# Output unit 1 multiplied by halves kept over finished queries, value sums a tile ahead, and a reordered prologue

### Which function is being tuned?

```python
hn = rmsnorm(x, ln_mix_pre)
q, k, v = split(hn @ w_qkv, 3)                    # 16 heads
z = q @ k.T * 64 ** -0.5                          # strictly causal
log_stay = where(before, log_sigmoid(-z), 0)
log_pass = cumsum(log_stay, reverse=True) - log_stay
a = where(before, exp(log_sigmoid(z) + log_pass), 0)
x = x + rmsnorm((a @ v) @ w_o, ln_mix_post)
g, u = split(rmsnorm(x, ln_ffn_pre) @ w_gu, 2)
out = x + rmsnorm((silu(g) * u) @ w_down, ln_ffn_post)
```

### What was edited?

Output unit 1 is split like unit 0 (`SPLIT_O` goes from 1 to 2): its high half is written over the queries of heads that are done, its low half over its raw unit. In a value block the side copy and the sum of tile t + 1 come ahead of the high and low half of tile t. In the prologue the third pair of token tiles is loaded and split in halves, the second value unit too, the last two query units have places of their own, and the first two query units are multiplied before the seventh column tile rather than between the fifth, sixth and seventh.

```diff
-SPLIT_O = 1
+SPLIT_O = 2
+V_PLACES = AHEAD + EARLY
+W_OQ = 8
@@ slot_of
-        return {0: S_SLOTS[0], 4: V_SLOTS[0], 6: V_SLOTS[1]}.get(UNITS[n][1])
+        return {0: S_SLOTS[0], 1: W_OQ, 4: V_SLOTS[0], 6: V_SLOTS[1]}.get(UNITS[n][1])
@@ raw_of
+    if UNITS[n][0] == "q" and UNITS[n][1] >= KT - 2:
+        return V_PLACES + UNITS[n][1] - (KT - 2)
     if n < FFN0:
-        return n % RAWS
+        return n % RAWS if n < INDEX["q", KT - 2] else (n - 2) % RAWS
@@ allocation: the places lie under V
+            raw_v = alloc(under_v, "raw_v", [P, 2, D])
@@ w_hi
+            if s == W_OQ:
+                return q_hi2[:, 1:5, :, :].rearrange("p a h c -> p (a h c)")
@@ x_piece
-            kt, toks = (2 * pair + j % 2, cols(j // 2)) if i < 8 else (i - 4, slice(0, SEQ))
+            kt, toks = (2 * pair + j % 2, cols(j // 2)) if i < 12 else (i - 6, slice(0, SEQ))
@@ sync: order of the loads
-            load_unit(INDEX["v", 0, 1])
-            load_x(2, every, x_pair[2])
+            load_values(2)
+            load_x(2, near, x_pair[2])
+            load_x(2, far, x_late[2])
+            load_values(3)
             load_unit(INDEX["q", 0])
+            load_unit(INDEX["q", 1])
             load_x(3, every, x_pair[3])
@@ ScalarE, value block
+            def copy_side(q, t):
+                if t == 0:
+                    act.wait_ge(k_lo, 4 * q + 2)
+                act.wait_ge(v_full, NT * q + t + 1)
+                nc.scalar.activation(v_side_copy(t), v_side(t), ACT.Copy).then_inc(v_moved, 1)
...
+                    copy_side(q, 0)
                     for t in range(NT):
+                        if t + 1 < NT:
+                            copy_side(q, t + 1)
                         v_high(q, t)
@@ ScalarE, prologue (VectorE's order answers to it)
             values_high(2)
-            tokens_high(8)
+            for i in range(8, 12):
+                tokens_high(i)
             values_high(3)
             square(3)
             split_hi(INDEX["q", 0])
-            tokens_high(9)
+            split_hi(INDEX["q", 1])
+            tokens_high(12)
             square(4)
-            split_hi(INDEX["q", 1])
-            tokens_high(10)
+            split_hi(INDEX["q", 2])
+            tokens_high(13)
             square(5)
-            split_hi(INDEX["q", 2])
-            tokens_high(11)
             square(6)
+            square(7)
             split_hi(INDEX["q", 3])
-            square(7)
@@ VectorE, value block
+            def add_side(q, t):
+                dve.wait_ge(v_moved, NT * (q - 1) + t + 1)
+                if t >= 2:
+                    dve.wait_ge(v_lo, NT * q + t - 1)
+                nc.vector.tensor_tensor(v_sum(t), v_main(t), v_side_copy(t), ALU.add).then_inc(v_added, 1)
...
+                    add_side(q, 0)
                     for t in range(NT):
+                        if t + 1 < NT:
+                            add_side(q, t + 1)
                         v_low(q, t)
@@ TensorE, prologue
-            for pair in range(2):
+            for pair in range(3):
                 for half in (range(0, 4), range(4, NT)):
                     for kt in range(2 * pair, 2 * pair + 2):
                         first_values(kt, half)
-            for kt in range(4, KT):
-                first_values(kt)
-                if kt < KT - 1:
-                    q_unit(kt - 4)
+            q_unit(0)
+            q_unit(1)
+            first_values(6)
+            q_unit(2)
+            first_values(7)
```

More of the change, by code:

```diff
@@ L151, in encoder_rows @@
         w_hi04, w_lo04 = w04[:, 0, :, :], w04[:, 1, :, :]
+        with ExitStack() as under_v:
+            alloc(under_v, "first_tiles", [P, 2 * D])
+            raw_v = alloc(under_v, "raw_v", [P, 2, D])
         V = alloc(ctx, "V", [P, NT, QUARTER // 2, 4, HD], F32R)
@@ L212, in encoder_rows @@
         x_pair = [sem(f"x_pair{i}") for i in range(KT // 2)]
-        x_late = [sem(f"x_late{i}") for i in range(2)]
+        x_late = [sem(f"x_late{i}") for i in range(3)]
         table_ready = sem("table_ready")
-        v_first = sem("v_first")
-        raw_in = [sem(f"raw_in{b}") for b in range(AHEAD + EARLY)]
+        v_begun = [sem(f"v_begun{u}") for u in range(V_UNITS)]
+        raw_in = [sem(f"raw_in{b}") for b in range(V_PLACES + 2)]
         gain_in = sem("gain_in")
@@ L297, in w_hi @@
             s = slot_of(n)
+            if s == W_OQ:
+                return q_hi2[:, 1:5, :, :].rearrange("p a h c -> p (a h c)")
             return w_hi04[:, s, :] if s < 4 else w_hi47[:, s - 4, :]
         def w_lo(n):
-            if n < FFN0:
+            if n < FFN0 and slot_of(n) != W_OQ:
                 return w_lo04[:, slot_of(n), :]
@@ L336, in raw_at @@
             b = raw_of(n)
+            if b >= V_PLACES:
+                return raw_v[:, b - V_PLACES, :]
             if b >= AHEAD:
@@ L357, in x_arrived @@
             pair = x_piece(i)[0] // 2
-            return (x_late[pair] if i < 8 and i % 4 >= 2 else x_pair[pair]), 16
+            return (x_late[pair] if i < 12 and i % 4 >= 2 else x_pair[pair]), 16
         def x_steps(kt, t):
-            return 4 * (kt // 2) + t // 4 * 2 + kt % 2 + 1 if kt < 4 else kt + 5
+            return 4 * (kt // 2) + t // 4 * 2 + kt % 2 + 1 if kt < 6 else kt + 7
         def v_cols(j):
@@ L422, in load_unit, with load_values @@
                     sp.wait_ge(*used(INDEX["v", VQ - 1, V_UNITS - 1]))
-                elif raw_of(n) >= AHEAD:
+                elif raw_of(n) >= AHEAD and raw_of(n) < V_PLACES:
                     sp.wait_ge(z_full, 2 * 10)
-                elif raw_of(n) >= RAWS + F_RAWS:
+                elif RAWS + F_RAWS <= raw_of(n) < V_PLACES:
                     slot = raw_of(n) - RAWS - F_RAWS
                     sp.wait_ge(*used(next(m for m in range(FFN0 - 1, -1, -1) if slot_of(m) == slot)))
-                elif raw_of(n) >= RAWS:
+                elif RAWS <= raw_of(n) < V_PLACES:
                     sp.wait_ge(k_full, 2 * PAIRS)
                 sp.dma_start(raw_at(n), units[n]).then_inc(raw_in[raw_of(n)], 16)
[L432 to L438, removed]
-            load_unit(INDEX["v", 0, 1])
-            load_x(2, every, x_pair[2])
+            def load_values(j):
+                sp.dma_start(raw[:, j // 2, v_cols(j)],
+                             units[j // 2, :, v_cols(j)]).then_inc(raw_in[j // 2] if j % 2 else v_begun[j // 2], 16)
+            near, far, every = slice(0, NT // 2), slice(NT // 2, NT), slice(0, NT)
+            load_x(0, near, x_pair[0])
+            load_values(0)
+            load_x(0, far, x_late[0])
+            load_values(1)
+            load_x(1, near, x_pair[1])
+            load_x(1, far, x_late[1])
+            load_values(2)
+            load_x(2, near, x_pair[2])
+            load_x(2, far, x_late[2])
+            load_values(3)
             load_unit(INDEX["q", 0])
+            load_unit(INDEX["q", 1])
             load_x(3, every, x_pair[3])
-            for n in range(INDEX["q", 1], INDEX["o", RAWS]):
+            for n in range(INDEX["q", 2], INDEX["o", RAWS]):
                 load_unit(n)
@@ L477, in values_high @@
                 n = INDEX["v", 0, j // 2]
-                act.wait_ge(*((v_first, 16) if j == 0 else (raw_in[raw_of(n)], 16)))
+                act.wait_ge(*((v_begun[j // 2], 16) if j % 2 == 0 else (raw_in[raw_of(n)], 16)))
                 last = nc.scalar.activation(w_hi(n)[:, v_cols(j)], raw_at(n)[:, v_cols(j)], ACT.Copy)
@@ L489, in square @@
                 act.wait_ge(x_pair[kt // 2], 16)
-                if kt < 4:
+                if kt < 6:
                     act.wait_ge(x_late[kt // 2], 16)
@@ L495, in square @@
                                      ACT.Square, scale=RMS_SCALE).then_inc(squared, 1)
+            def copy_side(q, t):
[3 more added lines that the diff above has]
+                nc.scalar.activation(v_side_copy(t), v_side(t), ACT.Copy).then_inc(v_moved, 1)
             def v_high(q, t):
-                act.wait_ge(v_full, NT * q + t + 1)
                 if q:
-                    if t == 0:
-                        act.wait_ge(k_lo, 4 * q + 2)
-                    nc.scalar.activation(v_side_copy(t), v_side(t), ACT.Copy).then_inc(v_moved, 1)
                     act.wait_ge(av_done, QUARTER * q)
                     act.wait_ge(*v_added_by(q, t))
+                else:
+                    act.wait_ge(v_full, t + 1)
                 nc.scalar.activation(v_parts(t)[0], v_bank(q, t), ACT.Copy, scale=rstd[:, t:t + 1]).then_inc(v_hi, 1)
@@ L544, in _ @@
             for t in range(6):
+                if t == NT // 2:
+                    act.wait_ge(*low_ready(INDEX["q", KT - 1]))
                 v_high(0, t)
@@ L610, in _ @@
                         heads_high()
+                    q = (e + 1) // QUARTER
+                    copy_side(q, 0)
                     for t in range(NT):
-                        q = (e + 1) // QUARTER
+                        if t + 1 < NT:
+                            copy_side(q, t + 1)
```

(20 more changed lines are left out.)

### Where does the old version spend its time?

One profiled execution on the slowest core, in us unless ns is written; L12 is line 12 of the kernel. 1 busy time (PEld: TensorE's weight loads), 2 busy tenths in 40 slices (PEclk: granted clock), 3 DMA queues, 4 the chain that ended last, 5 costly groups with the idle time before them and its releaser, 6 DMA issues.

```text
span 367.9 us, 5049 instructions; the slowest of 8 cores (365.7 to 367.9 us)
## 1 busy us (share of the span) xinstructions
PE 355.2 (97%) x1857; PEld 294.1 (80%) x1857; DVE 295.4 (80%) x432; ACT 221.5 (60%) x366; POOL 10.8 (3%) x20
## 2 busy tenths in 40 slices
PE   5889999999999999999999999999999999999993
PEld 2889988878888888888888888876678788888882
DVE  1599588799856889746899756789899999999993
ACT  3788474765244675244665244656689677777751
POOL 4000203000000000000000000000000000000000
PEclk9999999999999999999999999999999999999998
DMA  6985741013002111002011006759999999999801
GB/s 170 342 282 179 228 116 59 22 39 112 0 20 96 33 37 48 2 7 107 25 38 54 0 2 228 250 153 292 300 368 338 347 335 342 322 327 350 278 2 57
DMA packets 20520, 58.01 MB, mean 158 GB/s; under 512 B 2960, under 2 KB 7312, under 8 KB 20496
## 3 DMA queue, kind: packets, MB, share of 16 engines
q1 hardware_dynamic: 20208, 57.16, 47.6%
q10 hardware_dynamic: 288, 0.53, 0.4%
HBM read 57.16 MB, written 0.52 MB: 157 GB/s over the span
## 4 chain that ended last, share of the span: by engine, by line
PE 65%; issue 25%; DMA 4%; DVE 2%; SPq 1%; ACT 1%; POOL 0%; POOLq 0%; DVEq 0%
PE bank L1013 12%; PE bank L987 9%; PE bank L989 9%; PE bank L988 9%; PE bank L1015 5%; PE bank L1139 4%; DMA x_in<-in_xT 4%; PE bank L1127 4%; PE bank L1158 3%; PE bank L1113 2%; PE bank L1114 2%; PE bank L1029 1%; PE bank L1031 1%; PE bank L1030 1%; PE bank L1012 1%
## 5 line engine op out<-in xcount | busy, mean ns | idle before, releaser
L1013 PE MATMUL bank<-w,hnT_hi 128*128 128x512 f32 x192 | 68.1, 399 | 0.0
L987 PE MATMUL bank<-hnT_hi,w 128*128 128x512 f32 x128 | 50.9, 398 | 0.0
L989 PE MATMUL bank<-hnT_hi,w 128*128 128x512 f32 x128 | 50.0, 391 | 0.0
L988 PE MATMUL bank<-hnT_lo,w 128*128 128x512 f32 x128 | 49.9, 390 | 0.0
L1015 PE MATMUL bank<-w,hnT_lo 128*128 128x256 f32 x168 | 47.1, 280 | 0.0
L838 DVE TENSOR_TENSOR_SCAN stay<-stay,diag_one 128x512 f32<-128x512 f32 x32 | 40.0, 1252 | 8.0 <-ACT A L573 6.6
L1013 PEld LDWEIGHTS bank<-w,hnT_hi 128*128 128x128 f32 x192 | 35.3, 188 | 6.7
L565 ACT ACTIVATE kk<-k_tmp 64x512 fp32r<-64x512 f32 x32 | 20.2, 631 | 29.7 <-DVE k_tmp L765 29.5
L473 ACT ACTIVATE w<-raw 128x1024 fp32r<-128x1024 f32 x28 | 29.3, 1055 | 6.7 <-PE bank L989 4.6
L1015 PEld LDWEIGHTS bank<-w,hnT_lo 128*128 128x128 f32 x168 | 31.7, 189 | 0.7
L717 DVE TENSOR_TENSOR w<-raw,w 128x1024 fp32r<-128x1024 f32 x23 | 27.9, 1220 | 4.7 <-ACT w L473 4.7
(11 more groups left out here) (157 smaller groups left out, 797.9 us busy)
## 6 DMA issues: line engine op xcount, KB each, us to landing
raw<-in_units SPq DMA_DIRECT2D x39, 512.0 KB, 4.4
raw_f<-in_units SPq DMA_DIRECT2D x39, 512.0 KB, 12.9
raw_e<-in_units SPq DMA_DIRECT2D x14, 512.0 KB, 15.0
x_in<-in_xT SPq DMA_DIRECT2D x4, 512.0 KB, 10.6
x_in<-in_xT SPq DMA_DIRECT2D x2, 1024.0 KB, 14.1
raw_ahead<-in_units SPq DMA_DIRECT2D x2, 512.0 KB, 7.5
raw_h<-in_units SPq DMA_DIRECT2D x2, 512.0 KB, 6.5
raw<-in_units SPq DMA_DIRECT2D x2, 256.0 KB, 8.3
```

Source lines behind the costliest of these rows:

```text
L987: nc.tensor.matmul(dst, a_hi_, b_hi, start=start, stop=False)
L988: nc.tensor.matmul(dst, a_hi_, b_lo, start=False, stop=False)
L989: return nc.tensor.matmul(dst, a_lo_, b_hi, start=False, stop=stop)
L1013: mm = nc.tensor.matmul(both, hi, w04[:, :, slot_of(n), w], start=(kt == 0), stop=(kt == KT - 1))
```

### What were the times without the change?

| | before |
|---|---|
| median of 3 runs | 370.33 us |
| the profiled execution's own time | 369.73 us |
| its span on the slowest core | 367.9 us |
| TensorE matmul busy | 355.2 us (97%) |
| VectorE busy | 295.4 us (80%) |
| ScalarE busy | 221.5 us (60%) |
| read from memory | 57.16 MB |
| mean granted TensorE clock, per core | 0.995 to 0.998 |

### What happened to the run time?

The kernel needs nearly the same time, 0.48% less.

The change makes the kernel faster by half a per cent: the ratio to the kernel before is 0.9952, with a 95% interval of 0.9932 to 0.9972, which is 1.8 us (1.0 to 2.5) of 370.33 us, or 368.6 us on the scale of the forecast. The plain median of the 21 executions after is 368.7 us; that of 21 executions before is 386.8 us, since 13 of those took over 385 us, as executions do in which some of the cores run at a lower clock, and the ratio leaves such executions out. The forecast was 369.2 us.

A forecast was written before the change was run, and what follows sets the result against it. The prediction took TensorE, busy for 97% of the span, to bound the kernel; 370.33 us less 1.1 us in the prologue, with 0.0 for output unit 1 and the value sums, gave 369.2 us, range 367.9 to 370.6 us.

The forecast's parts named there:

- the wait before the fifth tile: Prologue: TensorE's 1.09 us wait before the fifth column tile was to vanish, tokens being ready at 22.3 us; gain 1.1 us.
- the sum: Whole kernel: 370.33 us less 1.1 us gives 369.2 us; output unit 1 and the value sums count 0.0.
- three cuts in one chain: Prologue, third pair: half the landing awaited, 0.75 MB less ahead of it, half a tile to split; together 1.1 us.
- the order of the query units: Prologue: two query units come before the seventh tile, both split about a microsecond before TensorE comes to them.
- output unit 1, counted at 0.0: Output unit 1: 0.34 us less matmul time, taken back by TensorE's wait for VectorE's chain at 255.5 us; 0.0.
- the value sums a tile ahead: Three value blocks: shorten ScalarE's and VectorE's ping-pong where TensorE does not wait; counted 0.0.
- The way to the other side: Value blocks: late last tiles delay scores, three blocks losing about 1.1 us each; 372.5 us, with no chance of its own.

### Why was the prediction right and wrong?

**The main cause.** What the change gains, it gains for the most part in the prologue, the stretch before the mean squares in which TensorE multiplies eight column tiles of tokens and three query units. With the new prologue alone the median core took 365.4 us where the kernel before took 366.4; with output unit 1 and the value sums alone it took 366.1. In the profile before, every core's TensorE stood 0.41 to 1.81 us before the fifth column tile, waiting for the low half of the third pair of token tiles. After, one core of eight still did, for 0.20 us, and the median core reached the mean squares at 36.4 us instead of 37.1.

The slowest core sets the time. It reached the mean squares at 39.13 us before (core 0) and at 37.45 us after (core 3). This 1.7 us is most of the 1.8 us between the two profiled spans, but not all of it is the change's. Both cores had stood at the first pair too, whose loads and splits are the same in both kernels, for 1.30 and 1.26 us, and came out of it at 13.46 and 13.12 us. So 0.34 us is scatter from before the changed part, which fell the right way, and 1.34 us is the changed part: 25.67 us from there to the mean squares before, 24.33 us after.

**Right: the wait before the fifth tile goes, and the sum gave 1.1 us for it.** The prologue alone measured 1.0 us on the median core. That it comes so close is partly luck. The 1.1 us was the wait of one core; over the cores of the kernel before the wait was 0.83 us in the mean. A new wait, below, takes some of the gain back on part of the cores, and on the slowest core the changed part gained 1.34 us.

**Half right: why it goes.** The prediction named three cuts in one chain: half a landing to wait for, fewer bytes ahead of it, and half a tile to split. They were undone in three ways. With the third pair loaded by one transfer the gain over the kernel before was 1.2 us on the median core; ScalarE waited for the landing again on five cores, but TensorE before the fifth tile on none. With both halves of the second value unit loaded ahead of the pair the gain was 0.95 us, and again TensorE did not wait there. With the pair loaded whole and also split whole it was 0.7 us, and two of six cores at full clock waited, 0.32 and 1.12 us. So neither the half landing nor the 0.25 MB less of values is needed by itself, and with the pair both loaded and split whole a part of the wait is back. In each of these gains some 0.2 to 0.3 us is output unit 1's. The half pieces were not undone by themselves, and the last two runs are of another chip than the first, so how the prologue's gain divides among the three cuts is not shown.

**Right: the order of the query units fits.** The prediction added up VectorE's pieces and found query units 0 and 1 split about a microsecond before TensorE asks. After the change, on the slowest core, VectorE splits both between 25.07 and 27.43 us, unit 0 until about 26.3 us. TensorE comes to unit 0 at 27.57 and to unit 1 at 28.96 us, so the margin is about 1.3 and 1.5 us:

```profile
25.07 2.36 DVE L745 TENSOR_TENSOR w<-raw,w 128x1024 fp32r<-128x1024 f32 x2
...
27.57 0.40 PE L1021 MATMUL bank<-w,hnT_hi 128*128 128x512 f32 x1
```

TensorE's order had to move with the producers': with its old order, the query units between the column tiles, and everything else new, all eight cores waited 0.95 to 1.67 us for unit 0, and the median core took 366.3 us, 0.1 us under the kernel before.

**Missed: a new wait before the seventh tile.** The prediction looked at the splits of the query units but not at the landing of the fourth pair behind their 1 MB. ScalarE waited 2.97 us for it on core 1, and three cores of eight lost 0.46 to 0.51 us on TensorE.

**The step that failed: output unit 1, counted at 0.0.** The prediction said that TensorE already waits for VectorE's chain at 255.5 us and that this chain runs without idle time, so that the whole saving is taken back. Both premises miss, narrowly. Split in halves the unit is six matmuls of 0.23 us instead of four records that take 1.72 us together, 0.34 us less. The one wait of 0.2 us on the weights' low halves that the kernel before has stands at 74.35 us, not at 255.5 us. At 255.5 us TensorE's matmuls followed each other with 0.04 us between: the low half that they need, begun at 254.73 us and done in 0.68 us, came just in time. The first two rows are of the kernel before, the last is of the kernel after:

```profile
74.35 1.25 PE L1139 MATMUL bank<-AT,V 128*128 128x256 f32 x8 [0.16 <-DVE AT L829]
255.54 1.25 PE L1139 MATMUL bank<-AT,V 128*128 128x256 f32 x8
253.75 1.24 PE L1174 MATMUL bank<-AT,V 128*128 128x256 f32 x8 [0.21 <-DVE AT L860]
```

And VectorE's chain had a small gap. Before, it ended the low halves of head 13's weights at 248.32 us, and head 14's scan began at 248.42 us, when ScalarE had ended the sigmoid at 248.39 us; that sigmoid waits for TensorE's scores, which stand behind unit 1. After, the sigmoid was done at 246.43 us, and VectorE began the scan at 246.63 us without standing. VectorE's and ScalarE's rows of the kernel before, then of the kernel after, counted from different starts:

```profile
247.03 1.29 DVE L829 TENSOR_TENSOR AT<-bank,AT 128x512 fp32r<-128x512 f32 x2
247.77 0.62 ACT L573 ACTIVATE A<-bank 128x512 f32<-128x512 f32 x1
248.42 2.61 DVE L838 TENSOR_TENSOR_SCAN stay<-stay,diag_one 128x512 f32<-128x512 f32 x2
```

```profile
245.43 1.29 DVE L860 TENSOR_TENSOR AT<-bank,AT 128x512 fp32r<-128x512 f32 x2
245.81 0.62 ACT L597 ACTIVATE A<-bank 128x512 f32<-128x512 f32 x1
246.63 2.60 DVE L869 TENSOR_TENSOR_SCAN stay<-stay,diag_one 128x512 f32<-128x512 f32 x2
```

From the start of the low halves to the start of the scan it is 1.39 us before and 1.20 us after, so VectorE's chain itself moved up by 0.2 us, and TensorE with it. The rest of the 0.34 us went into the new wait of 0.21 us at 253.75 us, where 0.04 us had been. This is the same on all cores: from output unit 0 to the turn into the last stage, behind the output projection, TensorE took 21.33 to 21.36 us before and 21.15 to 21.17 us after. With the new prologue but unit 1 left plain it was 21.33 to 21.36 us, with unit 1 split and the old prologue 21.15 to 21.18. So the term is 0.2 us and not 0.0; on the median core's whole span this half of the change gained 0.3 us, with an error of 0.1.

The Trainium skill says in "FP8 and Floating Point Precision", section "TensorE Precision Notes", that a true FP32 matmul takes four passes through the array. The trace is close to it: one plain matmul of a unit took 0.86 us (1.72 us for two) and one on halves 0.23 us, 3.7 times less. Three products of halves took a fifth less than the plain one here, 1.38 us instead of 1.72.

**Right: the value sums a tile ahead bring nothing.** From the mean squares to output unit 0, the stretch with all three value blocks, TensorE took 203.31 to 203.44 us on the cores before and 203.33 to 203.49 after. With unit 1 and the value sums on the old prologue it took 203.29 to 203.44 us on the six cores at full clock. VectorE is done earlier and then stands longer for the next sigmoids, 2.22 us instead of 1.33 us. The end of the last value block on VectorE and the scan behind it, before and then after:

```profile
230.47 0.61 DVE L757 SCALAR_TENSOR_TENSOR V<-k_tmp,rstd,V 128x128 fp32r<-128x128 f32 x2 [0.64 <-ACT V L505]
232.42 2.61 DVE L838 TENSOR_TENSOR_SCAN stay<-stay,diag_one 128x512 f32<-128x512 f32 x2 [1.33 <-ACT A L573]
```

```profile
227.32 1.28 DVE L788 SCALAR_TENSOR_TENSOR V<-k_tmp,rstd,V 128x128 fp32r<-128x128 f32 x4
230.82 2.61 DVE L869 TENSOR_TENSOR_SCAN stay<-stay,diag_one 128x512 f32<-128x512 f32 x2 [2.22 <-ACT A L597]
```

The way to the other side that the prediction feared did not come true: that a high half waits for the next tile's sum too and so makes the last tiles of each block late for the scores that need their banks. TensorE has no such wait.

**The sum.** The direction was right and 368.6 us lies in the range, but the forecast change of 1.1 us stands at the low end of the measured 1.0 to 2.5 us. The two halves measured apart give 1.0 and 0.3 us on the median core, together 1.3; the whole gave 1.4 us, measured apart from them, and the same kernel differs by 0.25 us between two chips. Between the two profiled executions the slowest core's span fell by 1.8 us: 0.34 us of it was scatter ahead of the changed part, 1.34 us the changed part of the prologue, and 0.11 us the stretch from the mean squares to the turn (224.74 and 224.63 us). Differences of some tenths beyond that are within the interval and not settled.

### What carries over to other kernels?

Read a wait in the prologue on all cores, not on the slowest alone: landings scatter from core to core, the time is the maximum over the cores, and what shortens the chain on every core shortens the unlucky one's too. When a producer's pieces are moved ahead of another consumer's, move the consumer's order with them, or the wait only changes its name. Before counting a saving as absorbed by a saturated engine, look for the small gaps in its chain and at what ends them: a gap of 0.2 us that ends on the engine you relieve lets that much of the saving through. And look for the wait itself at the place where it is said to be: a total over the whole span does not say where it stands.

### What did the runs show of the hardware?

The same first loads landed at quite different times on the cores of one execution: before, ScalarE could split the later tokens of the first pair from 11.81 us on core 0 and from 8.47 us on core 2. Between the two kernels, which share this part, the cores traded places: TensorE's wait for these tokens was 1.30 us on core 0 before, and 1.26 us on core 3 after. TensorE's 13 warm-up matmuls of 128x512 took 5.09 us on core 0 and 4.41 us on core 1 of the same execution, although the records give the granted clock as 1.00 for the first 10 us of both; no run here shows what makes the difference. From 10 to 20 us each core moved 312 to 342 GB/s, before and after, with its transfer engines busy for nearly all of it (a share of 0.95 and more).
